# The gate's 24 columns as fp32 matmuls in four column groups, in place of a split 128-column panel

## The edit

`gate_columns` takes the place of the gate's panel: eight fp32 matmuls with 32 stationary columns each, tile k going to partitions 32*(k mod 4) of the same PSUM bank, over `hh`, h without a split. ScalarE packs the gate's weights to 8 x 32 columns with one copy, and GpSimd, in place of the gate's `w_lo`, adds `h_hi + h_lo` for the one and a half tiles of h that `hh` lacks. The four partial sums stay in their row groups through the copy and the four transposes; VectorE then adds them with a `tensor_reduce`, ScalarE takes the tanh on `G`, and VectorE scales it.

```diff
+P_GATE = B_MIX + MIX.index("gate")
+        gate_w = at("gate_w", [P, 256], O_WHI + 4096 * (P_GATE % 4))
...
+            def whole_h():
+
+                gp.wait_ge(h_low_dve, low_ready(1, 1, 0)[1])
+                gp.tensor_tensor(hh[:, 0, :], h_hi[:, 0, :].bitcast(F32), h_lo[:, 0, :].bitcast(F32), ALU.add)
+                gp.wait_ge(split_hi, P_GATE + 1)
+                gp.tensor_tensor(hh[:, 5, part(0)], h_hi[:, 5, part(0)].bitcast(F32), h_lo[:, 5, part(0)].bitcast(F32),
+                                 ALU.add).then_inc(split_done, 1)
...
-                    splits(start, B_MIX + MIX.index("kwin") + 1)
+                    splits(start, P_GATE)
+                    whole_h()
+                    splits(P_GATE + 1, B_MIX + MIX.index("kwin") + 1)
...
+            def gate_columns():
+
+                pe.wait_ge(split_done, P_GATE + 1)
+                for k in range(KT):
+                    q = 32 * (k % 4)
+                    ins = pe.matmul(psum[q:q + 32, MIX_BANK["gate"], :],
+                                    gate_w[:, 32 * k:32 * k + 32], hh[:, k, :],
+                                    start=(k < 4), stop=(k >= 4))
+                ins.then_inc(panels_used, 1)
...
-            k8_panel("gate")
+            gate_columns()
...
-                        pe.wait_ge(gates_taken, 1)
+                        pe.wait_ge(gates_summed, 1)
...
+                if isinstance(p, int) and p == P_GATE:
+                    act.activation(gate_w[:, :].rearrange("p (k c) -> p k c", c=32),
+                                   raw[:, slot % 2, :].rearrange("p (k c) -> p k c", c=P)[:, :, 0:32],
+                                   ACT.Copy).then_inc(split_hi, 1)
+                    return
...
-            act.activation(vT[:, 0, :], bank(MIX_BANK["gate"]), ACT.Tanh, scale=0.5).then_inc(act_evac, 1)
+            act.activation(vT[:, 0, :], bank(MIX_BANK["gate"]), ACT.Copy).then_inc(act_evac, 1)
...
+            act.wait_ge(gates_summed, 1)
+            act.activation(G[:, :, :], G[:, :, :], ACT.Tanh, scale=0.5).then_inc(gates_tanh, 1)
             take_k(0, "kslc")
...
-            gt = psum[:, 4, :].rearrange("p (t c) -> p t c", c=P)[:, :, 0:24]
-            dve.tensor_scalar(G[:, :, :], gt, 0.5, 0.5, ALU.mult, ALU.add).then_inc(gates_taken, 1)
+            gt = psum[:, 4, :].rearrange("p (t q c) -> p t c q", t=TT, c=32)[:, :, 0:24, :]
+            dve.tensor_reduce(G[:, :, :], gt, AX.X, ALU.add).then_inc(gates_summed, 1)
...
+            dve.wait_ge(gates_tanh, 1)
+            dve.tensor_scalar(G[:, :, :], G[:, :, :], 0.5, 0.5, ALU.mult, ALU.add).then_inc(gates_taken, 1)
```

More of the change, by code:

```diff
@@ L356, in build @@
         gates_T = sem("gates_T")
+        gates_summed = sem("gates_summed")
+        gates_tanh = sem("gates_tanh")
         gates_taken = sem("gates_taken")
```

## The computation

```python
def token_mixer(h, w_mix_in, ...):
    z = h @ w_mix_in
    u_pool, q, k_cmp, v_cmp, k_slc, v_slc, k_win, v_win, g_nsa, g_br = jnp.split(z, splits, axis=-1)
    y_a = pool_mixer(u_pool, pool_w, pool_scale) @ w_branch_a
    y_b = nsa_attention(q, k_cmp, ..., g_nsa, ...) @ w_branch_b
    ...

# in nsa_attention: g_nsa is 512 x 24, 8 heads times 3 branches
gates = jax.nn.sigmoid(g_nsa).reshape(b_, s_, N_KV, HEADS_PER_KV, 3)...
...
return g[..., 0:1] * o_cmp + g[..., 1:2] * o_slc + g[..., 2:3] * o_win
```

## Where the time went without the edit

| | |
|---|---|
| time, median of 3 runs | 1120.56 us (1120.21 to 1121.99) |
| span of the profiled execution | 1123.3 us |
| PE busy | 1113.4 us (99%), 5626 matmul records |
| PEld, DVE, ACT, POOL busy | 913.5, 509.7, 411.0, 529.9 us |
| chain that ended last | PE 98%, DVE 1% |
| all idle time of PE that a releaser explains | 4.5 us: L675 1.3, L880 1.0, L623 on `h_lo` 1.0, L684 0.9, L673 0.3 |
| stretch 430.4 to 435.9 us | PE 5.50, DVE 5.26, ACT 4.04, POOL 3.61 us busy, clock 1.00 |
| stretch 448.3 to 466.0 us | PE 17.70, DVE 3.53, ACT 7.05, POOL 12.53 us busy, clock 1.00 |

### Profiler output for the unedited kernel

The page is one execution under the profiler, slowest core; times in us unless marked ns, Lnnn a source line. Parts: engine busy times, 40 slices in busy tenths (PEclk is TensorE's granted clock), DMA queues, the critical chain, the costliest instruction groups (busy, mean ns, idle before and its releaser), DMA issues.

```text
span 1123.3 us, 15478 instructions
## 1 busy us (share of the span) xinstructions
PE 1113.4 (99%) x5626; PEld 913.5 (81%) x5626; DVE 509.7 (45%) x888; ACT 411.0 (37%) x653; POOL 529.9 (47%) x274
## 2 busy tenths in 40 slices
PE   8999999999999999999999999999999999999998
PEld 6788888888888997875578888898888888888887
DVE  5577756312221268268747775784222221112113
ACT  4453332223222283268623233257222232222212
POOL 2335544444444463559824453546444444445440
PEclk9999999999999999999999999999999999999998
DMA  9545555322333262201136653324433333333322
GB/s 373 191 155 201 181 184 182 116 93 84 88 102 103 74 254 96 85 20 38 48 116 212 215 187 123 127 62 140 141 113 112 127 116 94 89 88 101 96 59 75
DMA packets 52372, 142.13 MB, mean 127 GB/s; under 512 B 5728, under 2 KB 11872, under 8 KB 51040
## 3 DMA queue, kind: packets, MB, share of 16 engines
q1 hardware_dynamic: 51312, 136.25, 36.8%
q10 hardware_dynamic: 1008, 5.17, 1.2%
HBM read 139.31 MB, written 2.10 MB: 126 GB/s over the span
## 4 chain that ended last, share of the span: by engine, by line
PE 98%; DVE 1%; DMA 0%; ACT 0%; POOL 0%; issue 0%; DVEq 0%; ACTq 0%
PE psum L623 29%; PE psum L624 29%; PE psum L625 29%; PE psum L985 2%; PE psum L1036 2%; PE psum L1064 2%; PE psum L654 1%; PE psum L920 1%; PE psum L706 1%; PE psum L640 1%; DMA colv<-in_cols 0%; PE psum L1050 0%; PE psum L675 0%; PE psum L956 0%; PE psum L728 0%; PE psum L692 0%
## 5 line engine op out<-in xcount | busy, mean ns | idle before, releaser
L545 POOL TENSOR_TENSOR w_lo<-raw,w_hi 128x1024 fp32r<-128x1024 f32 x184 | 452.9, 2465 | 530.3 <-ACT w_hi L1157 529.9
L623 PE MATMUL psum<-h_hi,w_hi 128*128 128x512 f32 (+1 forms) x1016 | 384.9, 379 | 1.0 <-POOL h_lo L585 1.0
L624 PE MATMUL psum<-h_lo,w_hi 128*128 128x512 f32 (+1 forms) x1016 | 381.8, 376 | 0.0
L625 PE MATMUL psum<-h_hi,w_lo 128*128 128x512 f32 (+1 forms) x1016 | 381.8, 376 | 0.0
L1157 ACT ACTIVATE w_hi<-raw 128x1024 fp32r<-128x1024 f32 x184 | 192.7, 1051 | 148.3 <-PE psum L625 99.0
L623 PEld LDWEIGHTS psum<-h_hi,w_hi 128*128 128x128 f32 x1016 | 191.1, 188 | 40.8 <-issue 3.6
L625 PEld LDWEIGHTS psum<-h_hi,w_lo 128*128 128x128 f32 x1016 | 191.2, 188 | 34.8
L624 PEld LDWEIGHTS psum<-h_lo,w_hi 128*128 128x128 f32 x1016 | 191.3, 188 | 33.8
L1792 DVE SCALAR_TENSOR_TENSOR acc<-ada_raw,cact,acc 128x512 f32<-128x512 f32 x98 | 138.6, 1448 | 19.1 <-DMA ada_raw<-in_ada_w 18.6
L623 PE MATMUL psum<-act_hi,w_hi 128*128 128x512 f32 (+1 forms) x374 | 141.3, 378 | 0.0
L625 PE MATMUL psum<-act_hi,w_lo 128*128 128x512 f32 (+1 forms) x374 | 140.9, 377 | 0.0
(11 more groups left out here) (250 smaller groups left out, 1012.2 us busy)
## 6 DMA issues: line engine op xcount, KB each, us to landing
raw<-in_ffn_in SPq DMA_DIRECT2D x82, 512.0 KB, 3.3
ada_raw<-in_ada_w SPq DMA_DIRECT2D x112, 256.0 KB, 3.6
raw<-in_ffn_out SPq DMA_DIRECT2D x32, 448.0 KB, 3.3
raw<-in_mix_w SPq DMA_DIRECT2D x27, 512.0 KB, 3.4
ada_first<-in_ada SPq DMA_DIRECT2D x8, 1024.0 KB, 9.6
raw<-in_ffn_out SPq DMA_DIRECT2D x16, 512.0 KB, 3.5
raw<-in_branch_w SPq DMA_DIRECT2D x8, 512.0 KB, 3.8
raw<-in_mixout_w SPq DMA_DIRECT2D x8, 512.0 KB, 3.4
```

The lines of the kernel that those rows point to most:

```text
L545: gp.tensor_tensor(w_lo[:, slot, :], raw[:, slot % 2, :], w_hi[:, slot, :].bitcast(F32), ALU.subtract).then_inc(split_done, 1)
L623: pe.matmul(o_, w_hi[:, wslot, ws], xh, start=first, stop=False)
L624: pe.matmul(o_, w_hi[:, wslot, ws], xl, start=False, stop=False)
L625: return pe.matmul(o_, w_lo[:, wslot, ws], xh, start=False, stop=last)
```

## Expected

TensorE was taken to bound the kernel, busy 99% of the span. The gate's 5.44 us become 1.72 + 0.2 = 1.9 us, a gain of 3.5 us: 1120.6 - 3.5 = 1117.0 us, range 1115.9 to 1118.8 us.

## Measured

Run time stayed within half a per cent, down by 0.21%.

| | before | after |
|---|---|---|
| time, median of 11 runs each | 1121.99 us (1120.21 to 1124.87) | 1119.82 us (1117.97 to 1122.46) |
| ratio of times, 95% interval | | 0.9979 (0.997 to 0.9989) |
| span of the profiled execution | 1123.3 us | 1120.0 us |

The change makes the kernel 2.2 us (0.2%) faster, where 3.5 us were forecast. The eleven runs of before also have a higher median than the three from which the forecast started (1120.56 us).

The account below looks back on a forecast made before the run.

Parts of the forecast that it names:

- TensorE is the path at the gate: At the gate in the mixer: TensorE bounds the kernel, busy 99% of the span, with no idle time another engine ends.
- The panel's 5.44 us become 1.9 us: Gate's panel on TensorE: eight fp32 matmuls in four rounds take 1.72 us, plus 0.2 us for format changes; gain 3.5 us.
- Weights and GpSimd keep up, and reduce, tanh and scaling lie off the path: Behind the gate: low parts are ready in time, GpSimd's adds take at most 2.4 us, the rest precedes scores 40 us later.
- Nearly all of the gain should reach the end: From gate to kernel end: nearly all of the 3.5 us is kept, 1120.6 - 3.5 = 1117.0 us.
- Some of the gain may also be lost in the attention: In the attention, VectorE and ScalarE run close beside TensorE, so some gain may be lost; no size given.
- The rival with groups that don't overlap: At the gate: each column group reads its own tile of h, so 16 records take 6.9 us; about 1122.1 us, no gain.
- The base: Whole kernel before the change: the starting time of 1120.6 us from which the forecast subtracted the gain.

## Afterwards

### Why the prediction was wrong: the price at the gate was nearly right, the passage to the end was not

The change made the kernel 2.2 us faster, not 3.5 us. The main cause is a wait of TensorE for a late weight load at the first panel of the mixer's output projection, 260 us behind the gate: with that one load issued early in both kernels, the change was worth 3.04 us in place of 2.33 us. Of the 2.8 us by which the time was missed, half is this shortfall of the gain, and half a starting point that was taken 1.4 us too low. "At equal clock" below means a time less 0.70 us for each 0.001 of mean granted clock below 1.000, the slope over 35 runs of the kernel before.

**TensorE is the path at the gate: right.** With the gate's eight matmuls made three times over, the 32 more records cost 3.43 us, and 3.41 us of that loss were still there some 250 us later.

**The panel's 5.44 us become 1.9 us: right for the block, 0.2 us short with its edges.** The forecast counted four rounds of 0.43 us and 0.2 us for changing between fp32r and fp32; no row stood behind the 0.2 us. The block took 1.86 us, and the next product started 3.55 us earlier than before. But 0.06 us of that lead came from ahead of the gate, the block was entered 0.09 us late, and the product behind it lost 0.17 us in its first matmuls. From the last matmul ahead of the gate to the end of the next product it was 11.20 us before and 7.88 us after, so 3.32 us were won, and entering and leaving the fp32 form cost 0.4 us, not 0.2 us.

**Weights and GpSimd keep up, and reduce, tanh and scaling lie off the path: right.** GpSimd's additions took 2.0 us, less than the split of 2.4 us that they replace. Reduce, tanh and scaling took 0.56, 0.28 and 0.20 us, and VectorE still idled 2.79 us for the scores, which began 46 us behind the gate.

**"Nearly all of the gain should reach the end": wrong, and this is the step that failed.** The measured gain is 2.2 us. The kernel before shows no wait of TensorE at the output projection, and the forecast went by that. In fact the low part of the first panel was made about 0.8 us before TensorE wanted it, at the end of a chain: the load, issued right behind transfers of modulation weights, then ScalarE's rounding, then GpSimd's subtraction. Issue and demand both came 3.35 us earlier after the change; the load didn't land as much earlier. It took 7.0 us from issue to use where it had taken 4.7 us, and TensorE lost 1.56 us. With the change and without it, TensorE lost what a load took beyond 5.4 us. In three traces of the changed kernel TensorE lost 1.56, 0 and 0.42 us; in two of the kernel before, 0 and 0.16 us.

With that one load issued 11 us earlier the changed kernel gained 0.86 us at equal clock (0.44 to 1.25), and the kernel before 0.15 us (-0.15 to 0.42). With the early load in both, the change is worth 3.04 us at equal clock (2.67 to 3.40), against 2.33 us (1.98 to 2.66) without it. So of the 3.32 us won at the gate 1.0 us is missing at equal clock, and the wait explains 0.7 us of it (0.2 to 1.2). The other 0.3 us is within the intervals.

**"Some of the gain may also be lost in the attention": in one trace of six.** In the first trace of the changed kernel 3.34 us of the lead were left at 665 us, behind the attention. With the early load in both kernels the lead fell there from 3.37 to 3.05 us, where TensorE waited 0.22 us for VectorE. The other traces with the new gate lost under 0.1 us there.

**The rival with groups that don't overlap: wrong.** It priced sixteen records one after another at 6.9 us; they took 1.86 us.

**The base.** Of the 2.8 us by which 1119.8 us misses the forecast of 1117.0 us, 1.4 us is the starting point: the three runs known then had a median of 1120.56 us, eleven runs had 1121.99 us. The other 1.4 us is the gain. Either of the two alone would have given a time of about 1118.4 us. The runs of one kernel differ by over 4 us, largely by the clock: over 35 runs of before, 0.001 in the mean granted clock goes with 0.70 us. A range of 2.9 us about a median of three was too narrow for that.

**What stays open** is why the load is late more often in the changed kernel. At equal clock eleven of its 35 runs lie over 1.2 us above the mean of the same kernel with the early load (1117.6 us); of 93 runs of before, one lies so far above its own kernel with the early load (1120.6 us). It isn't the lead alone: with the gate's matmuls made three times the lead was gone, and a wait of 1.0 us was there in its one trace. It may be the overlap with the second panel's load: with that held back until the first panel was rounded, the first took 4.7 and 4.9 us. But the hold brought new waits worth 1.5 us in the kernel before, and didn't quiet the changed one, so this isn't shown. The Trainium skill, DMA: Bandwidth & Descriptors, "Why a DMA increments its semaphore by 16 and not by 1", says that a transfer is complete only when every DMA engine that carries a part of it has finished. The trace with the load of 7.0 us fits: the mean busy share of the DMA engines was 0.82 and 0.87 up to 686 us and then 0.19 up to 689 us, while the last parts still came in. What held those engines up wasn't tried.

### What to carry to other kernels

Where TensorE is the path, a small product is priced well by a block of the same form elsewhere in the trace: here four column groups ran in the time of one, and the block's price was right to 0.04 us. Price its edges too, up to where the matmuls behind it are back at their usual distance: here they cost 0.4 us. That a wait is missing from the trace doesn't mean there is slack: for each point downstream where a load, a split and a matmul meet, compare when the operand is ready with when it is wanted, and where only a microsecond is left, count on a part of the gain being lost or issue the load earlier. For an effect of 0.3%, take the base from more than three runs and compare times at the same granted clock.

### What the runs showed of the hardware

The granted clock falls to half in stretches that differ from one execution to the next. In the last norm, where TensorE makes small matmuls behind waits, the first trace of the kernel before had a mean clock of 0.50 from 1108 to 1112 us and the second 1.00, and the second gained 3.3 us on the first from 1106 us to the end of the same program.

Going from fp32r matmuls of 128 columns to fp32 ones of 32 and back cost 0.4 us beyond the rounds of the fp32 block itself: 0.09 us at the entry, 0.14 us beyond four rounds of 0.43 us in the block, and 0.17 us in the first twelve matmuls behind it, alike in every trace.

A load of 512 KB with the same neighbours in the queue took 4.7 to 7.0 us from issue to use, over six traces. With the load behind it held back it took 4.7 and 4.9 us.

SyncE's issues of these two loads took 0.43 us, but in the two traces of the kernel before one of them took 1.50 and 1.96 us, where a packet of 16 KB for an instruction queue, 0.98 and 1.73 us long, was under way at the same moment. In three traces of the changed kernel that packet came 4.0 to 4.9 us behind the first issue. Over all ten traces, from 60 us on, none of 2985 issues away from such a packet took over 0.65 us; of 75 that met one, 13 took 0.9 to 2.0 us and the others 0.33 to 0.55 us.
